# The last chunk of layer 1's attention queries as seven block products, with the turns and gates of the decode outputs moved behind it

### What does this kernel compute?

```python
h = rmsnorm(x, norm_mix[i])
z = h @ ret_w_in[j]                       # 1024 -> q, k, v, g and the attention's queries
mix, ns = retention_mixer(z[..., :RET_MIX_W], ret_states[j], pos, ret_gn[j])
q_x = z[..., RET_MIX_W:]
xa = cross_attn(q_x.reshape(B, T, XA_HEADS, XA_DIM), mem_ks[i], mem_vs[i])
x = x + jnp.concatenate([mix, xa], axis=-1) @ w_out
x = x + hier_moe(rmsnorm(x, norm_ffn[i]), ...)
```

### What was edited?

Chunk 13 joins the block chunks. Its results go straight into the query tile, its copies into the two tiles that held the gates' tanh, and its banks are 3, 2, 1 and 0. The third quad of state products comes between its fourth and fifth product, the fourth quad behind the fifth product. VectorE takes the norm of the decode outputs ahead of the chunk's first outputs, and the last two state updates between the outputs. The transposes of the decode outputs come behind the chunk; their four multiplications come in the attention, behind its first two maxima and normalisations. The slot with the sums is given back by the last chunk in `RIN_BLOCKS`.

```diff
-RIN_BLOCKS = (2, 3, 5, 6, 8, 9, 11, 12)
+RIN_BLOCKS = (2, 3, 5, 6, 8, 9, 11, 12, 13)
...
         def block_banks(c):
 
+            if c == 13:
+                return [v3(bank[b][:, 0:T], 2) for b in (3, 2, 1, 0)]
...
+        def block_out(c):
+
+            return qx[:, 4:8, :] if c == 13 else zr
+
+        def block_kept(c):
+
+            return (v3(th[0], 2), v3(th[1], 2)) if c == 13 else (kept_r, u_r)
...
-            project_in("rin", 13, hT, last_drained)
-            pe.wait_ge(S("qx_out1"), 4)
-            pe.wait_ge(S("d_state"), 64)
-            pe.wait_ge(S("d_out"), 1)
+            def last_begins(what):
+
+                pe.wait_ge(S("mixing"), rin_mixed({"top": "c22", "side": "u3", "third": "c21", "fifth": "c12"}[what], 12))
+
+            block_in(13, last_begins, lambda: state_quad(H - 1, 2), lambda n: None if n else state_quad(H - 1, 3))
+            pe.wait_ge(S("r_normed"), 9)
+            pe.wait_ge(S("d_state"), 16 * H)
+            for e in range(4):
+                mm = pe.transpose(bank[7][:, e * P:(e + 1) * P], on[:, 0, e * P:(e + 1) * P], C("ident"))
+            mm.then_inc(S("r_oturn"), 1)
+            pe.wait_ge(S("mixing"), rin_mixed("c21", 13))
             attention(1)
...
-            for o in range(4):
-                act.wait_ge(S("rin_sum"), rin_count(13, o + 1))
-                act.activation(qx[:, 4 + o, :], rin_banks(13)[o], ACT.Copy).then_inc(S("qx_out1"), 1)
-                if o == 1:
-                    store_state(H - 1, 1)
+            for what in ("p1", "u2", "p5"):
+                keep(13, what)
+            store_state(H - 1, 1)
             attention(1)
...
             last_output(12)
+            group_norm([odec], [on[:, 0, :]], lambda q: dve.wait_ge(S("d_odec"), H), H)
+            first_outputs(13)
             states_out(H - 1, 2)
-            group_norm([odec], [on[:, 0, :]], lambda q: dve.wait_ge(S("d_odec"), H), H)
+            later_outputs(13)
             states_out(H - 1, 3)
-            dve.wait_ge(S("r_oturn"), 9)
-            for e in range(4):
...
-            dve.wait_ge(S("qx_out1"), 4)
-            dve.wait_ge(S("mixing"), rin_mixed("c12", 12))
-            attention(1, 16)
+            last_output(13)
+
+            def decode_out():
+
+                dve.wait_ge(S("r_oturn"), 9)
+                for e in range(4):
+                    dst = cat[:, 0:16, TP:T].rearrange("p (h e) t -> p h e t", e=4)[:, :, e, :]
+                    dve.tensor_tensor(dst, dst, bank[7][:, e * P:(e + 1) * P].rearrange("p (h t) -> p h t", h=H),
+                                      ALU.mult)
+
+            dve.wait_ge(S("mixing"), rin_mixed("c12", 13))
+            attention(1, 16, decode_out)
...
+            block_sums(13)
             pool.wait_ge(S("r_var"), H + 1)
             pool.tensor_tensor(gv[:, 0:1], mv[:, 1:2], C("neghalf")[:, 0:1], ALU.pow).then_inc(S("r_pow"), 1)
+            last_sum(13)
```

More of the change, by code:

```diff
@@ L1371, in _ @@
                     block_in(3 * h + 3, query_begins(h), lambda: fold_outputs(H - 1), lambda n: state_quad(H - 1, n))
[L1373 to L1380, removed]
-                    for e in range(4):
-                        mm = pe.transpose(bank[7][:, e * P:(e + 1) * P], on[:, 0, e * P:(e + 1) * P], C("ident"))
-                    mm.then_inc(S("r_oturn"), 1)
-            project_in("rin", 13, hT, last_drained)
-            pe.wait_ge(S("qx_out1"), 4)
-            pe.wait_ge(S("d_state"), 64)
-            pe.wait_ge(S("d_out"), 1)
+            def last_begins(what):
[7 more added lines that the diff above has]
+            pe.wait_ge(S("mixing"), rin_mixed("c21", 13))
             attention(1)
@@ L1473, in keep @@
                     act.wait_ge(S("mixing"), rin_mixed("c11", c))
-                act.activation(u_r if what == "u2" else kept_r, fifth if what == "p5" else top, ACT.Copy) \
+                kept, u = block_kept(c)
+                act.activation(u if what == "u2" else kept, fifth if what == "p5" else top, ACT.Copy) \
                    .then_inc(S("kept"), 1)
@@ L1659, in _ @@
             store_state(H - 1, 0)
-            act.wait_ge(S("mixing"), rin_mixed("c12", 12))
-            for o in range(4):
-                act.wait_ge(S("rin_sum"), rin_count(13, o + 1))
-                act.activation(qx[:, 4 + o, :], rin_banks(13)[o], ACT.Copy).then_inc(S("qx_out1"), 1)
-                if o == 1:
-                    store_state(H - 1, 1)
+            for what in ("p1", "u2", "p5"):
+                keep(13, what)
+            store_state(H - 1, 1)
             attention(1)
@@ L2203, in first_outputs @@
                 top, side, third, fifth = block_banks(c)
+                kept, u = block_kept(c)
                 dve.wait_ge(S("rin_sum"), rin_count(c, 2))
                 dve.wait_ge(S("kept"), rin_kept("p1", c))
-                dve.tensor_tensor(zr[:, 0:2, 0:half_t], kept_r, side, ALU.add).then_inc(S("mixing"), 1)
+                dve.tensor_tensor(block_out(c)[:, 0:2, 0:half_t], kept, side, ALU.add).then_inc(S("mixing"), 1)
                 dve.wait_ge(S("rin_sum"), rin_count(c, 4))
                 dve.wait_ge(S("kept"), rin_kept("u2", c))
-                dve.tensor_tensor(u_r, u_r, third, ALU.add).then_inc(S("mixing"), 1)
+                dve.tensor_tensor(u, u, third, ALU.add).then_inc(S("mixing"), 1)
             def later_outputs(c):
                 top, side, third, fifth = block_banks(c)
+                kept, u = block_kept(c)
                 dve.wait_ge(S("kept"), rin_kept("p5", c))
                 dve.wait_ge(S("mixing"), rin_mixed("u3", c))
-                dve.tensor_tensor(zr[:, 2:4, half_t:T], u_r, fifth, ALU.add).then_inc(S("mixing"), 1)
+                dve.tensor_tensor(block_out(c)[:, 2:4, half_t:T], u, fifth, ALU.add).then_inc(S("mixing"), 1)
                 dve.wait_ge(S("rin_sum"), rin_count(c, 6))
-                dve.tensor_tensor(zr[:, 2:4, 0:half_t], u_r, side, ALU.add).then_inc(S("mixing"), 1)
+                dve.tensor_tensor(block_out(c)[:, 2:4, 0:half_t], u, side, ALU.add).then_inc(S("mixing"), 1)
             def last_output(c):
                 top, side, third, fifth = block_banks(c)
+                kept, u = block_kept(c)
                 dve.wait_ge(S("rin_sum"), rin_count(c, 7))
-                dve.tensor_tensor(zr[:, 0:2, half_t:T], kept_r, top, ALU.add).then_inc(S("mixing"), 1)
+                dve.tensor_tensor(block_out(c)[:, 0:2, half_t:T], kept, top, ALU.add).then_inc(S("mixing"), 1)
             def rope_in_place(x):
```

### Where does the old version spend its time?

One profiled execution on the slowest core, in us unless ns is written; L12 is line 12 of the kernel. 1 busy time (PEld: TensorE's weight loads), 2 busy tenths in 40 slices (PEclk: granted clock), 3 DMA queues, 4 the chain that ended last, 5 costly groups with the idle time before them and its releaser, 6 DMA issues.

```text
span 1157.5 us, 17239 instructions
## 1 busy us (share of the span) xinstructions
PE 1100.7 (95%) x7334; PEld 750.3 (65%) x7334; DVE 510.1 (44%) x1089; ACT 172.3 (15%) x410; POOL 154.0 (13%) x103
## 2 busy tenths in 40 slices
PE   8999999999999999979999999999999999987885
PEld 6589997987574545435767657576699755433342
DVE  5446665633213232345444545545465333322234
ACT  2001113013101111020201112020200131100002
POOL 0000001510000000002432324340055100000000
PEclk9999999998999999989999999999999989999998
DMA  9973339835999999969436656487997369999993
GB/s 362 429 273 146 147 146 392 344 146 219 369 429 424 427 426 427 426 270 399 192 154 255 272 208 256 186 332 291 409 422 304 144 270 430 424 427 429 426 427 149
DMA packets 29904, 364.81 MB, mean 315 GB/s; under 512 B 3472, under 2 KB 3616, under 8 KB 7296
## 3 DMA queue, kind: packets, MB, share of 16 engines
q1 hardware_dynamic: 26928, 339.86, 71.4%
q10 hardware_dynamic: 1712, 19.17, 4.0%
q0 software_dynamic: 1184, 4.63, 1.0%
HBM read 339.32 MB, written 24.32 MB: 314 GB/s over the span
## 4 chain that ended last, share of the span: by engine, by line
PE 85%; DMA 13%; DVE 1%; issue 1%; ACT 0%; SPq 0%; DVEq 0%
DMA ring<-in_gu 10%; PE bank L1198 10%; PE bank L725 10%; PE bank L1134 9%; PE bank L910 7%; PE bank L1272 5%; PE bank L624 5%; PE bank L618 4%; PE bank L921 4%; PE bank L882 4%; PE bank L953 3%; DMA ring<-in_dn 3%; PE bank L766 3%; PE bank L1107 3%; PE bank L1191 2%; PE bank L683 1%
## 5 line engine op out<-in xcount | busy, mean ns | idle before, releaser
L910 PE MATMUL bank<-ring,arena 128*32 128x512 f32 x888 | 107.5, 619 | 27.3 <-DMA ring<-in_gu 27.3
L725 PE MATMUL bank<-arena,ring 128*128 128x144 f32 x896 | 110.4, 286 | 1.3 <-issue 1.3
L725 PEld LDWEIGHTS bank<-arena,ring 128*128 128x128 f32 x896 | 110.0, 190 | 1.5 <-issue 1.5
L910 PEld LDWEIGHTS bank<-ring,arena 128*32 128x32 f32 x888 | 28.0, 112 | 97.0 <-issue 67.8
L1933 DVE TENSOR_TENSOR xT<-xT,bank 128x288 f32<-128x288 f32 x128 | 58.2, 455 | 39.2 <-PE bank L953 35.6
L953 PE MATMUL bank<-arena 128*128 128x288 f32 x256 | 70.2, 417 | 3.2 <-issue 2.8
L953 PEld LDWEIGHTS bank<-arena 128*128 128x128 f32 x256 | 46.5, 192 | 27.3 <-issue 11.2
L1198 PEld LDWEIGHTS bank<-ring 128*128 128x128 f32 x448 | 56.2, 190 | 6.0 <-issue 6.0
L882 PE MATMUL bank<-arena 128*128 128x256 f32 x256 | 60.0, 388 | 0.0
L2400 POOL TENSOR_TENSOR ring<-ring 128x1024 f32<-128x1024 f32 x8 | 18.9, 2359 | 307.1 <-DVE arena L2260 307.1
L1198 PE MATMUL bank<-ring 128*128 128x144 f32 x448 | 58.2, 287 | 0.0
(11 more groups left out here) (329 smaller groups left out, 1589.6 us busy)
## 6 DMA issues: line engine op xcount, KB each, us to landing
ring<-in_gu SPq DMA_DIRECT2D x55, 2048.0 KB, 21.6
ring<-in_dn SPq DMA_DIRECT2D x28, 2048.0 KB, 20.2
ring<-in_rin SPq DMA_DIRECT2D x14, 2048.0 KB, 13.4
ring<-in_cin SPq DMA_DIRECT2D x8, 2048.0 KB, 27.3
ring<-in_kc SPq DMA_DIRECT2D x8, 2048.0 KB, 10.1
ring<-in_vc SPq DMA_DIRECT2D x8, 2048.0 KB, 9.5
ring<-in_st SPq DMA_DIRECT2D x8, 2048.0 KB, 8.2
out_rs<-ring ACTq DMA_DIRECT2D x8, 2048.0 KB, 7.1
```

The costliest lines, as they stand in the source:

```text
L725: mm = pe.matmul(out[:, o, :], w[:, o, k, :], x[:, k, :], start=(first and o == 0 and k == 0), stop=(k == 3), skip_group_check=True)
L910: mm = pe.matmul(bank[2][32 * e:32 * e + 32, :], xt[:, k, 32 * e:32 * e + 32], w[2 * e + kk], start=(k == 0), stop=(k == KD - 1), skip_gro ...
```

### What were the times without the change?

| | before |
|---|---|
| time, median of 3 runs (us) | 1158.29 |
| the runs (us) | 1157.0, 1158.29, 1161.25 |
| span of the profiled execution (us) | 1157.5 |
| TensorE busy | 1100.7 us, 95% |
| VectorE busy | 510.1 us, 44% |
| ScalarE busy | 172.3 us, 15% |
| GpSimd busy | 154.0 us, 13% |
| mean traffic of the DMA engines | 315 GB/s |

### What did the forecast say?

The prediction took the stream of loads, ending with the first output weight chunk, to bound the output projection's start. A projection 4 to 7 us late, attention's 2 us inside, nothing given back, made 1163.3 us, range 1158.3 to 1167.5.

### Did it help?

Slower: a run takes 0.80% more time than it did.

The changed kernel takes 1168.11 us (median of 4 runs, 1167.81 to 1172.31) beside 1158.59 us of the kernel before (4 runs): a ratio of 1.0080, 95% interval 1.0052 to 1.0107. It is slower by 9.5 us.

What follows compares the result with a forecast made beforehand.

Steps and rivals of the forecast that it cites:

- The saved product on TensorE: Chunk 13: seven block products take 15.1 us instead of 16.3, but wait for VectorE's mixing; attention starts only 0.4 us sooner.
- The late issues: Load stream: second key load, issued at 788.98, goes to about 806; last state store, issued at 799.34, to about 807.
- The store's duration and what it passes on: Last state store: next value load's slot free at 819 to 822, output chunk lands at 842 to 846, projection 4 to 7 us late.
- case for the other side: Store and loads drain faster, the output chunk lands on time and the saved product shows: 1157.0 us.
- an earlier pile of loads: Loads beside the last state store: without the earlier pile, store and loads would drain faster; part of the 1157.0 us case.
- The 23.9 us from the free slot to the landing of the first output weights: Load stream ahead of layer 1's output projection: slot free at 819 to 822, plus 23.9 us, gives landing at 842 to 846.
- The clock: TensorE's clock behind the wait for the output projection: the forecast has no term for it.
- The late keys: Attention: late key loads cost it about 2 us, inside the projection's delay of 4 to 7 us.
- Nothing of the delay is given back later: Route and experts behind the output projection don't give back its late start of 4 to 7 us.

### Why was the prediction wrong?

The main cause of the outcome: the change delays two releases in the stream of loads, not any product. The slot that holds the weight sums is given back at the end of chunk 13 instead of chunk 12, so a key load and all value loads behind it go late, and the last state store goes 17.7 us after the first key load instead of 10.4, so that the value load waiting for its slot goes late as well. With just these two delays put into the kernel before, chunk 13 still dense, the time was 1.0077 of before (1.0047 to 1.0107), beside 1.0080 for the whole change. With the change kept and its last state products and updates moved ahead, so that the store went 11.2 us after the first key load, it was 1.0019 (0.9998 to 1.0041).

The prediction named this mechanism and the direction, slower, and gave 1163.3 us with a range to 1167.5. It gave a time slower by over 0.5% a chance of 0.40, and one within 0.5% of before 0.56. The measured 1168.11 us, 0.80% slower, lies above its range. The step that failed is the size of the delay that the late store passes on to the output projection, 5 us in the forecast and 8.2 us measured; the fall of the clock behind it, 1.7 us, was put at nothing. Point by point:

- The saved product on TensorE doesn't decide the time, as the loads end last: right. From the last product of chunk 12 to the first attention score the changed kernel took 18.30 us instead of 18.99 (787.78 to 806.08, and 788.95 to 807.94). The prediction said 0.4 us sooner; it was 0.7.
- The late issues: right. The second key load was put 17 us and the store 18 us behind the first key load; they came about 17 and 17.7 us behind it.
- The store's duration and what it passes on: mis-sized. The prediction let the slot behind the store come free 12 to 15 us after the store's issue, and no row was given for the shorter times; its case for the other side spoke of an earlier pile of loads being gone. But the store took 15.76 us, as a key and a value load went through the same DMA engines with it, 3.92 MB beside the 4.16 of the kernel before. With the store alone made late in the kernel before, 0.85 MB of loads went beside it, and it took 9.11 us. The Trainium skill, page "DMA: Bandwidth & Descriptors", section "Issuing engines are not separate DMA queues", says that transfers begun by different engines run on the same 16 DMA engines and interleave; the two durations agree with it. So the 7.3 us by which the store was issued later (17.7 us behind the first key load instead of 10.4) passed on whole, and the stage from the first key load to the projection grew by 8.2 us, from 51.84 to 60.01. The prediction gave 4 to 7 us and used 5, although its own sum, a slot free at 819 to 822 and 23.9 us from there to the landing, makes 4.5 to 7.5.
- The 23.9 us from the free slot to the landing of the first output weights: right. It was 24.0 us (821.26 to 845.24).
- The clock: left out. The prediction carried the late start of the projection to the end at its own size. But TensorE stood still for 3.35 us before the projection, and its first 6 us ran at a granted clock of 0.70, 0.50 and 0.95, which cost 1.7 us more; before, after a stand of 1.30 us, the clock stayed at 1.00.
- The late keys cost the attention about 2 us, inside the delay of the stage: right, 2.45 us.
- Nothing of the delay is given back later, in the route and the experts: right within 0.3 us. The profiled spans differ by 8.4 us although the changed execution reached the stage 1.2 us earlier, that is by 9.6, beside the 9.9 of stage and clock.

How far the two delays multiply is less clear than the cause itself. In the profiled executions the stage grew by 2.4 us with the late slot alone, by 1.7 with the late store alone and by 7.9 with both. Each alone also lost 1.7 us of clock in the projection and both together none, so that up to the end of the projection it is 4.0, 3.4 and 7.9 us, little more than a sum. In the times, 0.44%, 0.31% and 0.77%, the intervals are too wide to tell a sum from more than a sum.

The later stages are not equally long in every execution. With the slot alone late, with both delays in the kernel before, and with the changed kernel's store put early, the profiled execution lost 1.5 to 1.6 us less by its end than by the end of its projection. It is one execution of each, and why is open.

### What carries over to other kernels?

A buffer that a computation keeps, and a store that frees one, are release times for the loads that come next in the same order; a change that saves products but moves a release later is to be priced at the stream of loads first. Look for the transfer that ended the last wait of the stage, and follow its slots back to their last users. Putting only the delays into the old kernel is a cheap way to tell such a loss from that of the new computation.

### What did the runs show of the hardware that was not expected?

A wait of a few microseconds ahead of a long run of products can cost more than itself. The projection began after stands of TensorE of 1.30, 1.89, 2.58, 3.00, 3.07 and 3.35 us in six kernels. In the first two the granted clock behind it was 1.00, and its 560 records took 68.97 us. In the other four the clock was at 0.50 in a stretch of 2 us, and the records took 70.43 to 70.65 us, a loss of 1.5 to 1.7 us. Not every such wait did this: in the changed kernel, TensorE stood still for 2.45 us ahead of the last quarter of the decode scores and for 2.44 us ahead of the last quarter of the products with the cached values, and the granted clock was 1.00 in the 4 us behind each.

How long a store takes depended on what the loads moved meanwhile. The store of one 2 MB half of a head's states took 15.76 us with 3.92 MB of loads beside it, 9.11 us with 0.85 MB, and 6.7 us with 0.10 MB. In the changed kernel none of its packets moved in the first 4.5 us after its issue at 805.50, while the loads behind which it was issued moved 1.28 MB; when the same kernel's store was put early and issued at 801.16 with no load under way, its packets began at about 802.0.
